# Constant 128x128 products on TensorE ahead of its wait for the probabilities

## What was changed

TensorE runs products of two constant tiles (the identity and a tile of ones, 128x128, f32) and nobody reads what they write. In turn u there are 5 to 0 of them, by q and by the kind of head, written to the bank that the following transposes overwrite. They stand behind the wait for that bank (`pt_out`) and before the wait for the probabilities (`pd_done`), which was the first wait of the function before. In the turns -1 and 0, eight more are written to bank JB (5).

```diff
+BUSY_A, BUSY_C = (5, 5, 5, 4, 2, 1, 0, 0), (4, 4, 4, 3, 2, 1, 0, 0)
...
+            def keep_busy(n, bank):
+
+                for _ in range(n):
+                    pe.matmul(ps[:, bank, 0:P], ident[:], ones[:], start=True, stop=True)
+
             def turn(u):
                 h, q = UNITS[u]
-                pe.wait_ge(pd_done, u + 1)
                 if u == 0:
                     pe.wait_ge(m_done, NB)
                     pe.wait_ge(mc_done, NB)
...
                     i = GROUP_NO[u, g]
                     if i >= 2:
                         pe.wait_ge(pt_out, i - 1)
+                    if g == 0:
+
+                        keep_busy((BUSY_A if h < HA else BUSY_C)[q], 4 + i % 2)
+                        pe.wait_ge(pd_done, u + 1)
                     for k in range(min(4, q + 1 - 4 * g)):
...
             for u in range(-1, NU + 2):
                 if u + 1 < NU:
                     scores(u + 1)
+                if u <= 0:
+                    keep_busy(8, JB)
                 if u >= 2:
                     attend(u - 2)
```

## The computation

```python
def one_block(args):                       # A: one block of 128 queries
    qblk, q0 = args
    sc = jnp.einsum("bqhcd,bkhcd->bhcqk", qblk, k).astype(jnp.float32) * scale
    ...
    p = jax.nn.softmax(sc, axis=-1)
    pd = p[:, :, 0] - lam * p[:, :, 1]
    return jnp.einsum("bhqk,bkhd->bqhd", pd.astype(v.dtype), v)
...
# C: (window, dilation) in (128,1), (512,4), (2048,16), merged by softmax denominators
num, den, m = band_attn(to_sub(q), to_sub(k), to_sub(v), blk)
```

## Where the time went without the edit

| quantity | before |
|---|---|
| time, median of 3 runs | 808.09 us (806.72 to 809.2) |
| time of the profiled execution | 807.65 us |
| its span in the trace | 805.8 us |
| TensorE busy in the span | 728.4 us (90%) |
| VectorE busy | 523.1 us (65%) |
| ScalarE busy | 334.7 us (42%) |
| mean granted clock of TensorE | 0.924 |
| TensorE's share of the chain that ended last | 73% |
| VectorE's share of that chain | 13% |

### Its profile

One profiled execution on the slowest core, in us unless ns is written; L12 is line 12 of the kernel. 1 busy time (PEld: TensorE's weight loads), 2 busy tenths in 40 slices (PEclk: granted clock), 3 DMA queues, 4 the chain that ended last, 5 costly groups with the idle time before them and its releaser, 6 DMA issues.

```text
span 805.8 us, 11828 instructions
## 1 busy us (share of the span) xinstructions
PE 728.4 (90%) x4406; PEld 585.6 (73%) x4406; DVE 523.1 (65%) x845; ACT 334.7 (42%) x730; POOL 291.8 (36%) x195
## 2 busy tenths in 40 slices
PE   3699999999979999999898998797697699899996
PEld 2599998888858887888666765665565566678884
DVE  6756675355376688776668859978657784772122
ACT  7523332313212331221358467576287556551101
POOL 2244456565545456656134217104115510000000
PEclk9799999999989999999789588999595799999999
DMA  7753787967589689868613412002103402512221
GB/s 238 258 158 105 218 238 244 287 229 276 155 299 352 192 279 340 314 212 265 215 56 107 75 53 80 0 1 79 52 2 130 105 1 79 2 58 102 105 105 53
DMA packets 80243, 123.31 MB, mean 153 GB/s; under 512 B 13751, under 2 KB 57063, under 8 KB 80186
## 3 DMA queue, kind: packets, MB, share of 16 engines
q0 software_dynamic: 18432, 67.12, 24.9%
q1 hardware_dynamic: 61754, 55.43, 23.3%
HBM read 109.79 MB, written 12.77 MB: 152 GB/s over the span
## 4 chain that ended last, share of the span: by engine, by line
PE 73%; DVE 13%; ACT 5%; issue 4%; DMA 4%; SPq 0%; ACTq 0%; DVEq 0%
PE ps L1767 11%; PE ps L1768 10%; PE ps L1769 10%; PE ps L1828 7%; PE ps L1812 4%; PE ps L1900 4%; PE ps L1901 4%; PE ps L1902 4%; PE ps L1742 4%; PE ps L1795 3%; PE ps L1797 2%; PE ps L1796 2%; DMA qrep_c<-q_d 2%; PE ps L1845 2%; ACT E L1002 1%
## 5 line engine op out<-in xcount | busy, mean ns | idle before, releaser
L1767 PE MATMUL ps<-xh,wh 128*128 128x344 f32 x576 | 195.1, 339 | 1.5 <-DVE xl L1183 1.5
L1768 PE MATMUL ps<-xl,wh 128*128 128x344 f32 x576 | 185.3, 322 | 0.0
L1769 PE MATMUL ps<-xh,wl 128*128 128x344 f32 x576 | 185.1, 321 | 0.0
L1767 PEld LDWEIGHTS ps<-xh,wh 128*128 128x128 f32 x576 | 109.4, 190 | 23.0 <-issue 22.2
L1768 PEld LDWEIGHTS ps<-xl,wh 128*128 128x128 f32 x576 | 109.6, 190 | 0.0
L1769 PEld LDWEIGHTS ps<-xh,wl 128*128 128x128 f32 x576 | 109.4, 190 | 0.0
L728 POOL DMA_INDIRECT kbuf<-in_cache_a_k,index x64 | 78.9, 1232 | 73.4 <-DVE sc L1242 55.1
L736 POOL DMA_INDIRECT vbuf<-in_cache_a_v,index x64 | 66.1, 1033 | 96.5 <-PE ps L1742 82.8
L1240 DVE TENSOR_TENSOR prod<-kbuf,qrep 128x1024 f32<-128x1024 f32 x64 | 84.5, 1320 | 23.5 <-DMA kbuf<-in_cache_a_k,index 21.1
L721 POOL TENSOR_TENSOR wl<-wraw,wh 128x1024 fp32r<-128x1024 f32 x24 | 64.3, 2679 | 85.6 <-ACT wh L846 85.5
L1002 ACT ACTIVATE E<-T,negmax 128x128 f32<-128x128 f32 (+7 forms) x96 | 73.6, 768 | 27.8 <-DVE negmax L1381 27.7
(11 more groups left out here) (259 smaller groups left out, 1243.0 us busy)
## 6 DMA issues: line engine op xcount, KB each, us to landing
wraw<-in_w_in SPq DMA_DIRECT2D x24, 512.0 KB
gate_d<-passing SPq DMA_DIRECT2D x8, 516.0 KB, 2.9
TMP<-gate_d SPq DMA_DIRECT2D x8, 516.0 KB, 3.8
xraw<-in_x_prompt SPq DMA_DIRECT2D x8, 512.0 KB, 4.5
out<-nat SPq DMA_DIRECT2D x8, 512.0 KB
kc<-in_w_out SPq DMA_DIRECT2D x8, 512.0 KB, 3.3
x_res<-in_x_prompt SPq DMA_DIRECT2D x8, 512.0 KB, 3.8
out<-y_sb SPq DMA_DIRECT2D x8, 512.0 KB, 2.8
```

Of the source, the lines that this page charges most:

```text
L1767: pe.matmul(pr, wh[t % 2][:, k, :], xh[:, k, cols], start=(k == 0), stop=False)
L1768: pe.matmul(pr, wh[t % 2][:, k, :], xl[:, k, cols], start=False, stop=False)
L1769: ins = pe.matmul(pr, wl[t % 2][:, k, :], xh[:, k, cols], start=False, stop=(k == KT - 1))
```

## On the chip

The kernel now needs 2.8% more time.

With the products the kernel takes 831.56 us (median) against 808.74 us before: 1.0284 times as long, with a 95% interval from 1.0258 to 1.031. It is slower by 22.8 us. All the while TensorE's clock is better: the mean granted clock of the profiled execution rises from 0.924 to 0.952.

A forecast was written before the change was run, and what follows sets the result against it. The prediction took TensorE as the nearest thing to a limit in the attention stage. From 808.74 us before, 20 us won by a higher clock against 10 us paid for products gave 798 us, between 783 and 812 us.

The forecast's parts named there:

- the price of one product: Attention stage, TensorE: each product priced like a transpose, one more every 0.12 us at full clock, 21 us for all.
- half of it hidden: Attention stage, TensorE: half of the 21 us of all products counted as hidden in waits, leaving 10 us to pay.
- The gain of the clock: Attention stage, TensorE: at most 40 us to win back from work at half clock, half taken as won, 20 us.
- The fall after a wait of 1.43 us: TensorE at 439.7 us: the clock falls after this wait; a fuller engine around such waits should avert or shorten some falls.
- The long waits behind VectorE's other work: Attention stage, TensorE: on the slower side these waits stay; the five longest for the probabilities sum to 16.1 us.
- The rival: Attention stage: long waits stay, clock falls as before, products add unhidden 10 us: 818 us; chance 0.24 for slower by over 0.3%.

## Looking back

### Why the prediction was wrong

The forecast was 798 us: 20 us won by a higher clock, against 10 us for the products, the other half of whose time was to fall into waits.

**Main cause.** The constant products hold TensorE for 49.4 us in a stage where TensorE was already busy for 87% of the time. They raise the granted clock, which makes its other work 20.7 us shorter, and idle time shrinks by 6.1 us. What remains is 22.6 us: the stage grew from 312.9 to 335.5 us, and the kernel went from 808.7 to 831.6 us. With the products as single-record transposes in the same places it took 816.2 us, and with none of them, the wait still moved, 809.7 us (the kernel before, timed beside these two: 809.3 us). So it is the time of the products, and not the place of the wait. Nor did the later transposes hold up the other engines' work so that TensorE had to wait for it: its idle time in the stage fell, from 40.0 to 33.9 us.

**The step that failed first: the price of one product.** The prediction priced the products by the transposes, which "have their shape": one more every 0.12 us, 21 us for all 176. The 0.12 us was right for a record: eight records of products at 706.12 us hold the engine for 0.99 us. But a product of two f32 tiles is two records and a transpose one. The trace before had the transposes of L1812 as 288 records for 288 tiles, and the products of the four C heads' tiles with the values (L1828) as 288 records for the 144 in the program; it could have been read off there. The 49.4 us are 352 records at 0.124 us, 43.6 us, and the rest is mostly the extra of those that ran at half clock. The Trainium skill's page "FP8 and Floating Point Precision", under "TensorE Precision Notes", gives true FP32 four passes through the array. The trace agrees in so far as a product takes two records, 0.25 us, where a transpose takes one of 0.12 us; how many passes a record holds no run here shows.

**The second: half of it hidden.** The prediction took half of the products' time as falling into waits. For 49.4 us of products, idle time shrank by 6.1 us. It added up idle time over the stage, 29 us in four stretches, and did not ask which units had it: before, TensorE waited for the probabilities of only eight of the 64 units, 17.9 us in all, while the products stand in 48. (The 16.1 us that the prediction took for the five longest are the five waits in C heads; three in A heads add 1.8 us.) Three of the eight, with 7.4 us, are units of seven or eight tiles, which have no products. In the other five the products can have filled about 3 us: an estimate from the trace before, with each wait counted no longer than its products at 0.25 us each. In the last two heads, where it had 1.8 us of idle time, 36 products alone made the kernel 7.7 us slower.

**What was right, and what was luck.** The gain of the clock was forecast as half of 40 us, 20 us; the rest of TensorE's work became 20.7 us shorter. That the size fits is luck. The half had no reason beside it, and it was taken for 21 us of filling, where the products made 49.4 us. Filling of nearer that length, the 27.7 us of the single-record transposes, made the other work only 13.6 us shorter, though transposes may differ from products in more than their time. The fall after a wait of 1.43 us did not come, as argued: with five products in each of the two turns around it the scores no longer waited. Of the 27 us at half clock that followed it before, 6.8 us are left, some 18 us later, behind a wait of 2.2 us that the kernel before did not have there. That the engine's idle time is what holds the clock down isn't shown: before, TensorE was busy without a gap from 442 to 463 us at half clock. Why the products shortened the falls stays open. The long waits behind VectorE's other work stayed, as feared: the longest was 7.9 us before and 6.5 us after.

**The rival.** The way to the slower side was named with 818 us: long waits and falls stay, and unhidden products cost 10 us. It had the direction, but not the mechanism: it had the clock fall as before, and the time at half clock went from 102 to 61 us, in nine shorter stretches where there had been six. With the price that was measured and hardly any of it hidden, 49.4 - 20.7 - 6.1 us comes out slower although the clock rises.

### What to carry to other kernels

Filling an engine to keep its clock is paid in that engine's own time: set the filler's measured time in the units that have no idle time against the shorter work where less of it runs at half clock. Here 49.4 us of products won 20.7 us and 27.7 us of transposes won 13.6 us, less than half in both. Price a filler by records of the same operation and type, not of the same shape, and count how many records one instruction leaves. A higher mean clock, or a busier engine, is no sign of a faster kernel.

### What the runs showed of the hardware

The clock fell to half in the midst of instructions that ran at full clock in another execution. With only the 16 products of the first two turns it fell at 393.9 us, after an idle time of 2.15 us and with TensorE then busy without a gap, and the 16 products took 6.7 us. With all the products the same start, with the same idle time of 2.15 us, kept its full clock until 407.9 us. I had expected the same instructions to meet the same clock. Nor does a full engine bring the clock back by itself: before, from 442 to 463 us, TensorE was busy for all of three windows of 7 us, and the granted clock was 0.50 in each. Over a whole execution the clock is steadier: the mean clock of the executions timed lies between 0.946 and 0.954 with all the products and between 0.906 and 0.930 without.
